# Two banks for the norm sums, f projections by chunks, ordered loads, and the two attention folds swapped, in a trunk kernel on eight cores

### What does this kernel compute?

```python
h = rmsnorm(x, norm_mix_g); q_pre, f_pre, i_pre, g_pre, p = split(h @ w_in)
f = lb + (1 - lb) * sigmoid(f_pre); k = 1 - f; q = silu(q_pre)
o = hgrn2_chunkwise(q, k, i_pre, log(f))      # S_t = diag(f_t) S_{t-1} + k_t v_t^T, o_t = S_t^T q_t
o_a = rms(o) * hgrn_norm_g * silu(g_pre); o_b = multiscale_pool(p, w_pool, pool_scale)
x = x + concat(o_a, o_b) @ w_out
x = x + softmax((rmsnorm(x, norm_x_g) @ w_xq) . (hm @ w_xk) / 16) . (hm @ w_xv) @ w_xo
x = x + square(relu(rmsnorm(x, norm_ffn_g) @ w_ff1)) @ w_ff2
return rmsnorm(x, final_norm_g)               # x: 4 x 4096 x 1024, float32
```

### What was edited?

- Sums alternate between banks 6 and 7 in the prefix and in the end, and a norm's sums wait only for the norm before it in the same bank. The projections of those stages use six banks.
- `f_chunks` makes all four f projections of prefix tiles 0 to 2 side by side, one 128-channel piece of the normed input at a time; the sums for the next tile stand behind projections instead of between them.
- The f and v weights are loaded in halves, f, then v, then x tile 1; w_in's P part comes before w_xv.
- P0's squares are on ScalarE and VectorE instead of ScalarE and GpSimd.
- Body 0 is ordered f, v, q with the sums, g, p, and its decay chain (scan, exps, ke, kx) runs beside q and g, with a second buffer for log f.
- `fold_attention` computes VO first and then A; both go through two staging buffers, spilled in eight pieces; w_out is loaded after the last VO product.
- GpSimd makes the decayed queries `qx` and `q2`, VectorE did; GpSimd's pool windows are split around its squares.
- The last MLP step's second projection and the last norm are done in two halves of 256 tokens, and the norm Z2 is applied between them.

```diff
-        NB = 7
+        def nb(n):
+            return 6 if n in ("P1", "P3", "m0", "Z1") else 7
+        def nb_before(n):
+            two = {"P0": None, "P1": None, "P2": "P0", "P3": "P1", "M": "P2", "m0": "P3", "m1": "M", "Z1": None, "Z2": "Z0"}
+            return two[n] if n in two else NORMS[NI[n] - 1]
...
-                if kc == 0 and NI[n] > 0:
-                    pe.wait_ge(s_hT, 8 * NI[n])
+                if kc == 0 and nb_before(n):
+                    need_hT(nb_before(n))
...
+            def f_chunks(T):
+                w = in_w(IN_F)
+                bb = [take(("f", T, h), "P", (s_th, 4 * T + h + 1)) for h in range(4)]
+                for kc in range(8):
+                    need_hT(f"P{T}", kc)
+                    for h in range(4):
+                        ins = pe.matmul(bank[bb[h]], w[:, kc, 128 * h:128 * h + 128], hT[T % 2][:, kc, :], start=(kc == 0),
+                                        stop=(kc == 7))
...
             for T in range(4):
-                need_hT(f"P{T}")
-                for h in range(4):
-                    f_proj(T, h, "P")
-                    if T < 2:
-                        sums(f"P{T + 1}", 2 * h)
-                        sums(f"P{T + 1}", 2 * h + 1)
+                if T < 3:
+                    f_chunks(T)
...
+                if T == 0:
+                    for kc in range(8):
+                        sums("P1", kc)
...
             def fold_attention():
...
+                for i in range(8):
+                    h, mc = divmod(i, 2)
+                    for half in range(2):
+                        b = take(("VO", i, half), "P", ((s_kvd if half else s_kva), 4 + i + 1))
...
                 for dc in range(8):
...
-                for half in range(2):
-                    pe.wait_ge(kv_in["xo"][half], 16)
-                    for i in range(8):
...
+                if i == 0:
+                    for h in range(4):
+                        f_proj(4, h, "P")
+                    for n in range(4):
+                        v_proj(4, n, "P")
+                    for h in range(4):
+                        head("q", h)
+                        sums("m1", 2 * h)
+                        sums("m1", 2 * h + 1)
+                    for h in range(4):
+                        head("g", h)
+                    p_proj(1)
+                    fold_attention()
+                    return
...
+            for d2 in range(4):
+                ff2_half(0, d2)
+                for kc in ((0, 1), (2, 3, 4), (5, 6, 7), ())[d2]:
+                    sums("Z2", kc)
+            for d2 in range(4):
+                ff2_half(1, d2)
+                sums_half(0, d2)
+            for d2 in range(4):
+                sums_half(1, d2)
...
+            def copy_stage():
+                for i in range(16):
+                    if i >= 4:
+                        a.wait_ge(st_out[i // 2 % 2], 16 * (i // 4))
+                    b = wait_full(("VO", i, 0) if i < 8 else ("A", i - 8, 0))
...
-            p.wait_ge(x_in[0][1], 16)
-            load_in(IN_F)
+            p.wait_ge(x_in[0][0], 16)
+            load_half(IN_F, 0)
+            load_half(IN_F, 1)
+            p.wait_ge(w_half[IN_F][0], 16)
+            load_half(IN_V, 0)
+            load_half(IN_V, 1)
...
-            squares("P0", xt[:, 0], loaded(0, 1))
-            load_in(IN_V)
...
+            load_in(IN_P)
             squares("P3", xt[:, 0], loaded(0, 2))
-            load_kv("xv", xv_w, w_xv_d)
-            load_in(IN_P)
             squares("M", memT, mem_ready)
+            load_kv("xv", xv_w, w_xv_d)
...
             for i in range(4):
                 if i:
                     kd_of(i - 1, 1)
+                    decayed_q(i - 1, 1)
+                windows(i, (0, 1))
...
-                windows(i)
+                windows(i, (2, 3))
                 kd_of(i, 0)
+                decayed_q(i, 0)
                 if i == 0:
-                    wait_full(("VO", 1, 7))
+                    wait_full(("VO", 7, 1))
...
-            s.wait_ge(w_in[IN_F], 16)
+            s.wait_ge(w_half[IN_V][0], 16)
             load_x(xp_d, 1, 1)
```

More of the change, by code:

```diff
@@ L179, in gcol, with lb_of @@
             return gains[:, c:c + 1]
+        def lb_of(i, p):
+            return Lb0 if i == 0 and p else Lb
         def spread(ap, n, w):
@@ L192, in build_program @@
         w_in = [sem(f"w_in{i}") for i in range(5)]
+        w_half = {u: [sem(f"w_in{u}_{i}") for i in range(2)] for u in (IN_F, IN_V)}
         wo_in = [sem(f"w_out_in{i}") for i in range(2)]
@@ L199, in build_program @@
         wp_in = sem("w_pool_in")
-        a_out = [sem(f"a_spilled{i}") for i in range(2)]
-        vo_out = sem("vo_spilled")
+        st_out = [sem(f"stage_spilled{i}") for i in range(2)]
         a_in = sem("a_back")
@@ L274, in res_f, with res_h @@
             return 64 + 8 * c + dc + 1
+        def res_h(half, d2):
+            return 64 + 8 * 15 + 4 * half + d2 + 1
         def pool_places():
@@ L405, in pe_prog @@
                         prefix_states(T - 1, 0)
+                    if T == 1 and n in (1, 2):
+                        for kc in range(4 * n - 4, 4 * n):
+                            sums("P2", kc)
+                    if T == 2 and n < 2:
+                        sums("P3", 4 + 2 * n)
+                        sums("P3", 5 + 2 * n)
                     if T and n == 2:
                         prefix_states(T - 1, 1)
+                if T == 0:
+                    for kc in range(8):
+                        sums("P1", kc)
             w = in_w(IN_P)
@@ L443, in fold_attention @@
                 pe.wait_ge(s_kvd, 4)
+                for half in range(2):
+                    pe.wait_ge(kv_in["xo"][half], 16)
+                for i in range(8):
+                    h, mc = divmod(i, 2)
+                    for half in range(2):
+                        b = take(("VO", i, half), "P", ((s_kvd if half else s_kva), 4 + i + 1))
+                        for e in range(2):
+                            ins = pe.matmul(bank[b], vT[:, 2 * h + e, 128 * mc:128 * mc + 128], xo_w[half][:, 2 * h + e, :],
+                                            start=(e == 0), stop=(e == 1))
+                        ins.then_inc(full[b], 1)
                 for dc in range(8):
@@ L596, in body @@
                 sums(nxt, 5)
-                if back:
-                    chain(m, 1)
-                    o_sums(m, 0)
+                chain(m, 1)
+                o_sums(m, 0)
                 head("g", 2)
@@ L609, in body @@
                     p_proj(i + 1)
[L610 to L614, removed]
+                for dc in range(8):
+                    out_proj(m, dc, "OUT")
             p_proj(0)
@@ L731, in pe_prog, with ff2_half, sums_half @@
                             sums(f"F{c + 2}", fc)
[L732 to L737, removed]
+                if c < 15:
+                    for dc in range(8):
+                        ff2(c, dc)
+                        if c > 12 and dc < 4:
+                            sums(f"Z{c - 13}", 2 * dc)
+                            sums(f"Z{c - 13}", 2 * dc + 1)
+            def ff2_half(half, d2):
+                b = take(("ff2h", half, d2), "F", (s_res, res_h(half, d2)))
+                u = FFI["2", 3, d2 // 2]
+                pe.wait_ge(ff_in[u], 16)
+                w = ffw[FFW[u][3]]
+                for j in range(2):
+                    c0 = 128 * ((2 * d2 + j) % 4)
+                    for fc in range(8):
+                        pe.wait_ge(s_u, 8 * 15 + fc + 1)
+                        ins = pe.matmul(bank[b][:, 256 * j:256 * j + 256], w[:, fc, c0:c0 + 128],
+                                        uT[1][:, fc, 256 * half:256 * half + 256], start=(fc == 0), stop=(fc == 7))
+                ins.then_inc(full[b], 1)
+            def sums_half(half, d2):
+                if d2 == 0:
+                    need_hT(("Z1", "Z2")[half])
+                pe.wait_ge(s_sqz, 24 + 4 * half + d2 + 1)
+                for j in range(2):
+                    ins = pe.matmul(bank[6 + half][:, 0:256], ones[:],
+                                    sq[d2 % 2][:, 256 * j:256 * j + 256], start=(d2 == 0 and j == 0),
+                                    stop=(d2 == 3 and j == 1))
+                ins.then_inc(s_sum, 1)
+            for d2 in range(4):
[7 more added lines that the diff above has]
+                sums_half(1, d2)
         def act_prog(a):
@@ L800, in act_prog @@
                     tanh_f(T, h)
-                if T < 2:
-                    rs(f"P{T + 1}")
+                a.wait_ge(s_sm, 4)
                 ln_f(T, 0)
-                if T:
[L805 to L820, removed]
+                if T == 0:
+                    copy_v(0, 0)
+                else:
+                    kdT_copy(T - 1, 0)
+                if T == 2:
+                    rs("P3")
+                ln_f(T, 1)
+                if T == 0:
+                    copy_v(0, 2)
+                    rs("P1")
+                else:
```

(164 more changed lines are left out.)

371 lines of the change are left out of this document (175 added, 196 removed).

### Where does the old version spend its time?

How to read it: one execution, slowest core, us unless ns; L and a number is a source line. 1 busy time by engine, 2 the same in 40 slices (tenths; PEclk the granted TensorE clock), 3 DMA queues, 4 the chain that set the end, 5 groups by cost and what they waited for, 6 DMA issues and landing times.

```text
span 1147.2 us, 17217 instructions; the slowest of 8 cores (1138.6 to 1147.2 us)
## 1 busy us (share of the span) xinstructions
PE 981.9 (86%) x4800; PEld 457.9 (40%) x4800; DVE 466.9 (41%) x724; ACT 388.1 (34%) x741; POOL 402.9 (35%) x417
## 2 busy tenths in 40 slices
PE   1768988459879788578999999999999999999983
PEld 0324643224334343233444444444444444444431
DVE  1378514723855836853434433311111112221344
ACT  2366523434445335263545522211111111112322
POOL 3655108214627328311222355433333333222200
PEclk8889989879989889788999999999999999999986
DMA  8999420271030021200600473002600400000113
GB/s 153 284 200 195 83 49 1 83 156 65 19 129 1 1 74 75 37 2 3 145 2 1 74 118 67 1 1 38 110 1 1 74 1 1 1 1 1 75 74 147
DMA packets 15061, 72.93 MB, mean 64 GB/s; under 512 B 2560, under 2 KB 2688, under 8 KB 10496
## 3 DMA queue, kind: packets, MB, share of 16 engines
q0 software_dynamic: 4896, 32.70, 17.3%
q1 hardware_dynamic: 10080, 39.13, 10.1%
HBM read 89.85 MB, written 14.68 MB: 91 GB/s over the span
## 4 chain that ended last, share of the span: by engine, by line
PE 67%; DVE 10%; issue 8%; POOL 6%; DMA 5%; ACT 4%; DVEq 0%; POOLq 0%; ACTq 0%; SPq 0%
PE psum L338 27%; PE psum L694 19%; PE psum L628 5%; PE psum L646 3%; POOL sb_scr L1562 3%; PE psum L333 3%; DMA sb_wreg<-w_out 2%; PE psum L552 2%; DMA sb_xt<-xp 2%; DVE sb_scr L1090 2%; PE psum L427 1%; DVE sb_xt L1090 1%; DVE sb_scr L1124 1%; DMA sb_wreg<-w_in 1%; PE psum L352 1%
## 5 line engine op out<-in xcount | busy, mean ns | idle before, releaser
L338 PE MATMUL psum<-sb_scr,sb_wreg 128*128 128x512 bf16 x1312 | 307.9, 388 | 22.8 <-DVE sb_scr L1090 10.5
L1238 DVE TENSOR_TENSOR sb_xt<-sb_xt,psum 128x512 f32<-128x512 f32 x192 | 130.1, 685 | 346.5 <-PE psum L694 296.7
L1491 POOL TENSOR_TENSOR sb_scr<-sb_xt 128x512 bf16<-128x512 f32 (+1 forms) x132 | 144.8, 1113 | 286.7 <-PE psum L333 217.8
L1641 POOL TENSOR_TENSOR sb_scr<-sb_scr 128x512 bf16<-128x512 f32 x128 | 132.5, 1041 | 242.7 <-ACT sb_scr L1054 242.7
L338 PEld LDWEIGHTS psum<-sb_scr,sb_wreg 128*128 128x128 bf16 x1312 | 128.9, 100 | 184.3 <-issue 40.4
L1054 ACT ACTIVATE sb_scr<-psum 128x512 f32<-128x512 f32 x128 | 76.4, 597 | 341.0 <-PE psum L338 321.2
L694 PE MATMUL psum<-sb_scr,sb_wreg 128*128 128x512 bf16 x768 | 172.2, 383 | 0.0
L1090 DVE SCALAR_TENSOR_TENSOR sb_scr<-sb_xt,sb_gains,psum 128x512 bf16<-128x512 f32 x128 | 86.8, 741 | 73.7 <-ACT psum L754 73.7
L694 PEld LDWEIGHTS psum<-sb_scr,sb_wreg 128*128 128x128 bf16 x768 | 75.6, 98 | 92.5 <-issue 3.8
L333 PE MATMUL psum<-sb_scr,sb_ones 128*128 128x512 bf16 (+1 forms) x168 | 63.8, 409 | 47.0 <-POOL sb_scr L1491 24.0
L628 PE MATMUL psum<-sb_wreg,sb_scr 128*128 128x512 bf16 x256 | 64.2, 409 | 0.0
(11 more groups left out here) (133 smaller groups left out, 1022.0 us busy)
## 6 DMA issues: line engine op xcount, KB each, us to landing
sb_wreg<-w_ff POOLq DMA_DIRECT2D x12, 1024.0 KB, 13.1
sb_xt<-xp SPq DMA_DIRECT2D x16, 512.0 KB, 15.6
sb_xt<-x SPq DMA_DIRECT2D x16, 512.0 KB, 13.7
y<-sb_xt SPq DMA_DIRECT2D x16, 512.0 KB, 3.0
sb_wreg<-w_in POOLq DMA_DIRECT2D x5, 1024.0 KB, 18.9
sb_scr<-w_ff POOLq DMA_DIRECT2D x4, 1024.0 KB, 15.5
sb_wreg<-w_xk POOLq DMA_DIRECT2D x2, 1024.0 KB, 18.2
sb_scr<-w_xv POOLq DMA_DIRECT2D x2, 1024.0 KB, 18.4
```

The source lines that it names most:

```text
L338: ins = pe.matmul(bank[b], w[:, kc, c0:c0 + 128], src[:, kc, :], start=(kc == 0), stop=(kc == 7))
L1238: v.tensor_tensor(x[:, dc, :], x[:, dc, :], bank[b], ALU.add).then_inc(s_res, 1)
L1491: p.tensor_tensor(sq_at(n, kc)[:, 0:w], src[:, kc, :], src[:, kc, :], ALU.mult).then_inc(s_sq, 1)
L1641: p.tensor_tensor(uT[c % 2][:, fc, :], r, r, ALU.mult).then_inc(s_u, 1)
```

### What were the times without the change?

| | us |
|---|---|
| median of 3 runs | 1148.72 |
| profiled execution | 1149.07 |
| its span, slowest core | 1147.2 |
| PE busy | 981.9 |
| DVE busy | 466.9 |
| POOL busy | 402.9 |
| ACT busy | 388.1 |

### What was expected?

The prediction took PE as the engine the rest serves, idle where the change acts and filled in the MLP. Savings of 13 + 10 + 11 + 13 = 47 us gave 1148.7 - 47 = 1102 us, range 1080 to 1128 us.

### Faster or slower?

Change in run time: -1.2%.

| | before | after |
|---|---|---|
| median, us | 1148.72 | 1134.18 |
| range of the undisturbed runs, us | 1146.71 to 1148.79 | 1133.81 to 1135.17 |
| ratio, 95% interval | | 0.988 (0.9861 to 0.990) |
| span of the profiled execution, slowest core, us | 1147.2 | 1132.6 |
| PE / DVE / ACT / POOL busy, us | 981.9 / 466.9 / 388.1 / 402.9 | 982.3 / 446.8 / 387.0 / 416.7 |

What follows compares the result with a forecast made beforehand.

Steps and rivals of the forecast that it cites:

- The prefix gains 13 us: Prefix: about half of 29 us of PE's waits for GpSimd's squares and normed input goes, 13 us.
- the 14.4 us piece: Prefix: longest part of PE's 18.9 us wait for GpSimd's squares, laid to next tile's sums standing between ready projections.
- Body 0 and the folds gain 10 us and the wait for w_out 11: Body 0, folds: decay chain leaves the folds' evictions, 10 us; w_out's 12.0 us wait nearly goes, VO preceding A, 11 us.
- some: Folds: staging eight spills gives back an unstated part of the gain, within the 10 us estimate.
- The prediction's example for body 0: Body 0 and folds: A waits 7.9 us for ScalarE's log, an example of the decay chain sharing engines with evictions.
- Bodies 1 to 3 are even: Bodies 1 to 3: VectorE is relieved, GpSimd, which releases the next kd, gets more; about even, no gain counted.
- The end gains 13 us: End: PE's norm waits go, Z2's norm leaves the path, half of Z3's sums and norm overlap; together 13 us.
- The faster side: Whole kernel: faster by over 0.2%, chance 0.94; within 0.2%, 0.02; slower by over 0.2%, 0.04.
- the 47: Whole kernel: total predicted saving in us, from prefix, body 0 with folds, the w_out wait and the end.

### Why was the prediction right in its direction and too large in its size?

**The main cause.** The change gains at its end, and only there on balance. The kernel before with the new end alone took 1135.4 us, 12.2 us less than before, ratio 0.9889 against 0.988 for the whole change. The rest gains about 15 us in the mixing tiles and later, and gives 15 us back: the prefix ends 12.0 us later, and the stretch from there to the fold of w_out (the memory, body 0 and the two folds) takes 3.3 us longer. These marks are of core 3, the slowest after the change.

**"The prefix gains 13 us", measured 12.0 us lost.** This is the step that failed most, by 25 us, and in two ways. The prediction added up the waits that PE's sums and projections had for GpSimd's squares (18.9 us) and for the norm (10.5 us) and took half.

First, it misread them. It held the 14.4 us piece for sums of the next tile that stand between ready projections. It is the start of the kernel, where PE waits from 0 us for the squares of tile P0, and 8.8 of the 10.5 us are P0's norm. The change does shorten that start: the first f projection begins at 20.6 us and not at 27.6. Of these 7 us, 4.7 are P0's norm, which VectorE begins sooner because the squares are done sooner and small work that stood ahead of it now stands behind; the prediction did not name that. The chunks, which begin before the norm has ended, make up the rest. So a gain of 7 us was there, mostly for another reason than the one given, and 19 us were lost after it. What is left of the start, 11.8 us of waits for P0's squares, only changed its name from GpSimd to ScalarE.

Second, it did not ask which wait comes last once others are gone. Taking a second bank for the norms leaves six for the projections. Then the last v projection of a tile needs the bank of the first, which ScalarE empties only behind its decay exponentials, which wait for a state step on VectorE, which stands behind a norm. PE waited 9.1, 7.8 and 3.7 us there. In tile 1 the second norm bank took away a wait of 9.4 us, and the six-bank ring put the 9.1 us at the same place; the other two are new. With ScalarE's two copies put ahead of the exponentials the three waits fell from 20.6 to 3.2 us and the kernel took 1127.1 us, not 1134.2. With VectorE's order and the folds' loads mended as well the prefix ended at 119.4 us and the kernel took 1115.3. Even so the prefix behind its start takes 99.5 us, against 97.2 before; so it is not shown that the two-bank norms gain anything there in themselves. The f chunks are not to blame for the loss: with the f projections one by one again, the first of them began 1.5 us later on core 3 and the kernel took 1138.1 us. A ring of seven banks beside the new norms was not tried.

PE lost more than the wait itself. The eight products after the 9.1 us wait took 3.57 us, those in a run of work 1.89 us, and the granted clock from 75 to 125 us was 0.82 and 0.80 in the changed kernel, 0.95 and 0.93 before. These are the lower and the higher of TensorE's two levels, 1.2 and 2.4 GHz, in changing shares. The Trainium skill, "TensorE: Matmul & The Clock Gate", in its part on the clock gate, says that the throttled state is the default and activity releases it; the trace agrees, with 3.57 us right behind an idle stretch and 1.89 us further on.

**"Body 0 and the folds gain 10 us and the wait for w_out 11", measured 3.3 us lost.** The wait for w_out, 12 us, is gone. But the loads were moved into each other's way. w_out's load, now issued between the VO and the A products, ran beside the spills of the staging buffers: ScalarE waited 11.4 us for one spill of VO before it could evict A into that buffer, and PE 14.4 us for A's evictions. w_pool's load, now the last in line, held ScalarE until 258 us, and behind it the copy of the transposed keys kd, for which PE waited 10.7 us. The prediction priced the staged spills as "some" and did not look at w_pool, 256 KB, at all. With w_out's load issued behind the A products the first wait fell to 3.2 us and the second rose to 24.0, with no gain in time (1135.5 us). With w_pool ahead of the x tile too the kernel took 1128.8 us, and w_pool still needed 18.0 us to land beside w_out, where it took 3.4 us before. What an issue of w_pool well ahead of w_out would give was not tried. The prediction's example for body 0, 7.9 us for which the A products wait for ScalarE's log, was misread too: line 864 of the kernel before is ScalarE's copy of the pool projection, and on core 6 it had itself waited 7.1 us for GpSimd's halo copy. No run isolates what the new order of body 0 is worth.

**"Bodies 1 to 3 are even", measured 11.0 us gained** from the fold of w_out to the first output projection of the third tile (189.1 to 178.1 us), and 3.9 us more up to MLP step 14. This made up for most of the loss before it, and the prediction had it at nothing. From 260 to 520 us, a window that holds not quite the same work in both, VectorE's busy time fell from 161.3 to 143.7 us while GpSimd's rose from 113.5 to 120.2, and PE's rose from 207.5 to 218.2. That fits the decayed queries' move off VectorE, which PE waits for in these stages; no run isolated it, so it is argued and not shown. GpSimd's longer list did cost something, 8.7 us of PE's waits for its squares from 275 to 520 us against 3.5, but less than the stretch gained as a whole.

**"The end gains 13 us", measured 13.1** between marks, 12.2 us as a run of its own. It was right for its reason: PE's 12.4 us of waits for norms after the 1000th microsecond are 1.6 us now, and the last norm on VectorE is half as long.

**Range and chances.** The faster side was right, by the end alone. That the rest came out at zero is chance: about 15 us that were not forecast from the fold of w_out on met about 15 us of loss that was not forecast either. The range failed because the prefix and the folds with body 0, 34 us of the 47, were sums of vanishing waits without a look at what the same engines owe next.

### What carries over to other kernels?

Look up when a wait stands before giving it a cause: the largest one here was the start of the kernel. A wait that vanishes is worth only the distance to the next one: before counting it, name the semaphore that then ends last, and follow it back through the in-order lists of the engines that empty banks. When a ring loses a bank, list for each fill which earlier fill it now takes over, and where on the evicting engine that eviction stands. Give small loads that gate an engine's list, 256 KB of weights here, a place ahead of the large ones.

### What did the runs show of the hardware?

- A load of 256 KB took 3.4 us where the DMA engines' share was 0.46 (220 to 225 us, core 3, kernel before). It took 18.0 us when issued 0.7 us behind two loads of 1024 KB on another queue, of which the second landed after 17.9 us; the share was 0.95 there (225 to 250 us), and four loads of 512 KB were issued behind it. The Trainium skill, "DMA: Bandwidth & Descriptors", under "Issuing engines are not separate DMA queues", says that DMAs from all engines run on the same 16 DMA engines and interleave. The trace agrees that they share: the small load took as long as the large one. The same page, under "Queues, rings and completion order", says that a completion is written only after all earlier writes of that DMA engine, across its queues; the 18.0 us would follow from that, but no run here tells it apart from plain sharing.
- TensorE's granted clock shows in the cost of one group: 3.57 us against 1.89 us for the same eight products, so each of the three long waits of PE in the prefix cost some 1.7 us more than its own length in the first group alone.
